# V projected for two heads at once, with 256 columns per product, in a hybrid attention and gating block

## What was changed

V is projected once for two heads: a V unit now covers two blocks of 128 rows and 256 columns (both heads), a quantum is two products of 256 columns, and the eviction writes both heads' V buffers. The phases in which a pair begins take 28 units (224 quanta), the others 12 (96). So the first stage has 28 units instead of 20, phase 0 then projects 12 for phase 1, phase 1 projects 28 for phase 2, and so on. In phases that project 12 units the last two steps take none. V lies in three buffers, all allocated from the start; the gating weights wst are loaded into one of the accumulator copies after the last transpose. The first stage's schedule allows 9 quanta a tile from tile 7 on, where it allowed 8 from tile 8 on, and takes a unit as soon as its own blocks are there.

```diff
-NPROJ = 20
+NPROJ = [28, 12, 28, 12, 28, 12, 28, 12]
+PROJ0 = [sum(NPROJ[:p]) for p in range(9)]
@@ quanta_of
+    total = 8 * NPROJ[p + 1]
-        if sum(max(0.0, (level + x) / 0.216) for x in want) < NQUANTA:
+        if sum(max(0.0, (level + x) / 0.216) for x in want) < total:
...
-    for x in want:
+    last = len(steps) - 1 - 2 * (NPROJ[p + 1] == 12)
+    for i, x in enumerate(want):
         owed += max(0.0, (high + x) / 0.216)
-        n = min(int(owed + 0.5), 8 - done % 8)
-        done = min(NQUANTA, done + n)
+        n = min(int(owed + 0.5), 8 - done % 8) if i < last else total - done
+        done = min(total, done + n)
@@ first_units
-    return [0, 1, 2, 8, 9, 10, 3, 11] + [12, 13, 14, 15] + [u for i in range(4, 8) for u in (i, 12 + i)]
+    return [0, 1, 2, 8, 9, 10, 3, 11] + list(range(12, 20)) + [u for i in range(4, 8) for u in (i, 12 + 2 * i, 13 + 2 * i)]
+
+def unit_blocks(u):
+    if u < 12:
+        return range(4 * (u % 8), 4 * (u % 8) + 4)
+    return range(2 * (u - 12), 2 * (u - 12) + 2)
@@ first_schedule
-        groups = max(0, (t - 2) // 4)
         ready = 0
-        while ready < NPROJ and (units[ready] % 4 + 4 * (4 <= units[ready] < 8 or units[ready] >= 16)) < groups:
+        while ready < NPROJ[0] and unit_blocks(units[ready])[-1] + 3 <= t:
             ready += 1
-        if t >= 8:
-            done = min(done + 8, 8 * ready)
+        if t >= 7:
+            done = min(done + 9, 8 * ready)
+def v_slots(pp):
+    return pp % 2, (1 if pp == 0 else 2)
+
+def v_slot(p):
+    return v_slots(p // 2)[1 - p % 2]
@@ buffers
-                V.append(sbuf(es1, "V%d" % b_, [128, NB, VW], BF16))
+            V3 = sbuf(es1, "V", [128, 3, NB, VW], BF16)
-            wst = sbuf(es1, "wst", [128, 8, 128], F32)
+            wst = fo[1][:].rearrange("p r e -> p (r e)")[:, 0:1024].rearrange("p (g t) -> p g t", g=8)
+        def v_out(p, u):
+            lo, hi = v_slots(p // 2)
+            t = unit_blocks(u)[0]
+            return V3[:, lo:hi + 1:hi - lo, t:t + 2, 0:128]
@@ sp_program
-            e.dma_start(out=wst[:], in_=wst_d.rearrange("g s t -> s g t")).then_inc(s_c2, 16)
+            e.wait_ge(s_xs, NB)
+            e.wait_ge(s_tp, NB)
+            e.dma_start(out=wst, in_=wst_d.rearrange("g s t -> s g t")).then_inc(s_c2, 16)
@@ quantum
-                    b4 = q // 2
-                    ht, lb = hT_blk((u - 12) * 4 + b4)
-                    for dc in range(4 * (q % 2), 4 * (q % 2) + 4):
-                        mm = e.matmul(bank(b)[:, b4 * 128:(b4 + 1) * 128], lhsT=ht[:, dc, lb * 128:(lb + 1) * 128],
-                                      rhs=wV[wi][:, dc, w0:w0 + 128], start=(dc == 0), stop=(dc == 7))
+                    b2 = q // 4
+                    ht, lb = hT_blk(unit_blocks(u)[b2])
+                    for dc in range(2 * (q % 4), 2 * (q % 4) + 2):
+                        mm = e.matmul(bank(b)[:, b2 * 256:(b2 + 1) * 256], lhsT=ht[:, dc, lb * 128:(lb + 1) * 128],
+                                      rhs=wV[wi][:, dc, :], start=(dc == 0), stop=(dc == 7))
@@ proj_evict (VectorE; ScalarE alike)
-                    e.tensor_copy(out=V[p % 2][:, vg * 4:(vg + 1) * 4, 0:128],
-                                  in_=bank(b).rearrange("p (b e) -> p b e", b=4)).then_inc(s_pev, 1)
+                    e.tensor_copy(out=v_out(p, u), in_=bank(b).rearrange("p (b h e) -> p h b e", b=2, h=2)
+                                  ).then_inc(s_pev, 1)
```

More of the change, by code:

```diff
@@ L39 @@
 SPAN = {128: 127, 256: 383, 512: 895}
-NQUANTA = 8 * NPROJ
 def head_steps(h):
@@ L102, in quanta_of @@
     done, owed, out = 0, 0.0, []
-    for x in want:
+    last = len(steps) - 1 - 2 * (NPROJ[p + 1] == 12)
+    for i, x in enumerate(want):
         owed += max(0.0, (high + x) / 0.216)
-        n = min(int(owed + 0.5), 8 - done % 8)
-        done = min(NQUANTA, done + n)
+        n = min(int(owed + 0.5), 8 - done % 8) if i < last else total - done
+        done = min(total, done + n)
         owed -= n
         out.append(done)
-    out[-1] = NQUANTA
     return out
@@ L227, in build_nc @@
             hT_oth = sbuf(es1, "hT_oth", [128, 8, NOWN * 128], BF16)
-            V, KT, QT, wQ, wK, wV = [], [], [], [], [], []
+            V3 = sbuf(es1, "V", [128, 3, NB, VW], BF16)
+            tri01 = sbuf(es1, "tri01", [128, 128], F32)
+            trim = sbuf(es1, "trim", [128, 128], BF16)
+            bias = sbuf(es1, "bias", [128, NBIAS], F32)
+            lamv = sbuf(es1, "lamv", [128, 4 * 64], F32)
+            junkp = sbuf(es1, "junkp", [128, 64], F32)
+            KT, QT, wQ, wK, wV = [], [], [], [], []
             for b_ in range(2):
-                V.append(sbuf(es1, "V%d" % b_, [128, NB, VW], BF16))
                 KT.append(sbuf(es1, "KT%d" % b_, [128, SEQ], BF16))
@@ L363, in evicted @@
         def evicted(p, u):
-            return NPROJ // 2 + NPROJ * (p - 1) + u + 1
+            return PROJ0[p] - NPROJ[0] // 2 + u + 1
+        def v_out(p, u):
+            lo, hi = v_slots(p // 2)
+            t = unit_blocks(u)[0]
+            return V3[:, lo:hi + 1:hi - lo, t:t + 2, 0:128]
         def full(eng, key):
@@ L434, in pool_program, with v_ones @@
             e = nc.gpsimd
-            def v_ones(b_):
-                e.memset(V[b_][:, :, 128:129], 1.0).then_inc(s_vones, 1)
-                e.memset(V[b_][:, :, 129:130], 0.0).then_inc(s_vones, 1)
+            def v_ones():
+                for i in range(3):
+                    e.memset(V3[:, i, :, 128:129], 1.0).then_inc(s_vones, 1)
+                    e.memset(V3[:, i, :, 129:130], 0.0).then_inc(s_vones, 1)
             def pair_weights(pp):
@@ L450, in gate_weights @@
                                 "(dc p) c -> p dc c", p=128)).then_inc(s_wh[n % NWB], 16)
-            v_ones(0)
+            v_ones()
             e.wait_ge(s_x[0], 16)
@@ L458, in pool_program @@
             e.wait_ge(s_htd, NOWN)
-            v_ones(1)
             pair_weights(1)
@@ L464, in pool_program @@
                 if n == FIRST[p] and p in (2, 4):
-                    e.wait_ge(s_proj, NPROJ * p)
+                    e.wait_ge(s_proj, PROJ0[p])
                     pair_weights(p // 2 + 1)
@@ L470, in pool_program @@
                     if step_weights == 0:
-                        e.wait_ge(s_proj, NPROJ * NH)
+                        e.wait_ge(s_proj, PROJ0[NH])
                     gate_weights(step_weights // 2, step_weights % 2)
@@ L507, in quantum @@
                     if q == 0:
-                        for t in range(4 * (u % 4), 4 * (u % 4) + 4):
-                            ht_done(e, t + NOWN * (4 <= u < 8 or u >= 16))
+                        for t in unit_blocks(u):
+                            ht_done(e, t)
                 elif q == 0:
@@ L535, in qk @@
                 if n == 0:
-                    e.wait_ge(s_pev, NPROJ // 2)
-                    e.wait_ge(s_pea, NPROJ // 2)
+                    e.wait_ge(s_pev, NPROJ[0] // 2)
+                    e.wait_ge(s_pea, NPROJ[0] // 2)
                 elif n == FIRST[p]:
@@ L559, in pv_block @@
                         e.wait_ge(s_oc[ob], g)
-                    mm = e.matmul(reg, lhsT=P[n % NP][:, m, i * 128:(i + 1) * 128], rhs=V[p % 2][:, NOWN * which + j, :],
+                    mm = e.matmul(reg, lhsT=P[n % NP][:, m, i * 128:(i + 1) * 128], rhs=V3[:, v_slot(p), NOWN * which + j, :],
                                   start=first, stop=False, skip_group_check=True)
@@ L566, in pv @@
                 if n == 0:
[L567 to L570, removed]
+                    e.wait_ge(s_vones, 6)
+                elif n == FIRST[p] and p % 2 == 0:
+                    e.wait_ge(s_pev, evicted(p, 27))
                 if which and i_d >= 0:
@@ L588, in pe_program @@
                     quantum(0, k)
-            for k in range(sched[-1], NQUANTA):
+            for k in range(sched[-1], 8 * NPROJ[0]):
                 quantum(0, k)
@@ L622, in pe_program @@
             e.wait_ge(s_exp, NSTEPS)
-            e.wait_ge(s_pev, evicted(NH - 1, NPROJ - 1))
+            e.wait_ge(s_pev, evicted(NH - 1, 11))
             e.wait_ge(s_wsb, 1)
@@ L719, in proj_evict @@
                 else:
-                    vg = u - 12
-                    ins = e.activation(out=V[0][:, vg * 4:(vg + 1) * 4, 0:128],
-                                       in_=bank(4 + i % 4).rearrange("p (b e) -> p b e", b=4), func=AF.Copy)
+                    ins = e.activation(out=v_out(0, u), in_=bank(4 + i % 4).rearrange("p (b h e) -> p h b e", b=2, h=2),
+                                       func=AF.Copy)
                 ins.then_inc(s_pea, 1)
@@ L739, in act_program @@
                 done = units
-            for k in range(done, NPROJ):
+            for k in range(done, NPROJ[0]):
                 if k % 2:
@@ L853, in proj_evict @@
                 b = 7
-                e.wait_ge(s_proj, NPROJ * p + u + 1)
+                e.wait_ge(s_proj, PROJ0[p] + u + 1)
                 if p == 0:
@@ L938, in dve_program @@
             e.wait_ge(s_c2, 80)
```

(2 more changed lines are left out.)

## The computation

```python
h = rms_norm(x, norm_g)                                   # (4, 4096, 1024)
q, k, v, z_a, u, vb, z_b, g_a, g_b = split(h @ w_in)      # each 1024 columns
# 8 heads; q and k: two maps of 64 columns each; v: 128 columns per head
s = einsum('bqhmd,bkhmd->bhmqk', q_block, k) * 64**-0.5
s = where(causal, s - slopes * dist, NEG_INF)
p = softmax(s)
a = p[:, :, 0] - lam * p[:, :, 1]
o = einsum('bhqk,bkhe->bqhe', a, v)
o = rms_norm(o, subln_g, 1e-5) * (1 - lam_init)
y_a = o * silu(z_a)
y_b = spatial_gating(gelu(u), gelu(vb), ...) * silu(z_b)
x = x + (sigmoid(g_a) * (y_a @ w_a) + sigmoid(g_b) * (y_b @ w_b)) @ w_out
y = rms_norm(x, final_g)
```

## The kernel as it stood

| what | value |
|---|---|
| time, median of 3 runs | 1346.15 us (1327.28 to 1462.93) |
| the profiled execution's own time | 1326.86 us |
| its span, slowest core | 1325.8 us (all cores 1319.5 to 1325.8) |
| mean granted TensorE clock | 0.974 to 0.977 |
| TensorE busy | 1233.2 us (93%) |
| ScalarE busy | 711.5 us (54%) |
| VectorE busy | 565.3 us (43%) |
| L560, weighted sum, 3192 products | 278.7 us busy |
| L544, scores, 1060 products | 181.3 us busy |
| L521, K and Q, 768 products | 77.3 + 73.5 + 72.4 us busy |
| L527, V, 2048 products | 74.5 + 74.1 us busy |
| TensorE idle before the transposes of the first stage | 35.6 us |

### Its profile

One profiled execution on the slowest core, in us unless ns is written; L12 is line 12 of the kernel. 1 busy time (PEld: TensorE's weight loads), 2 busy tenths in 40 slices (PEclk: granted clock), 3 DMA queues, 4 the chain that ended last, 5 costly groups with the idle time before them and its releaser, 6 DMA issues.

```text
span 1325.8 us, 27351 instructions; the slowest of 8 cores (1319.5 to 1325.8 us)
## 1 busy us (share of the span) xinstructions
PE 1233.2 (93%) x9886; PEld 682.6 (51%) x9886; DVE 565.3 (43%) x1041; ACT 711.5 (54%) x1131; POOL 133.4 (10%) x184
## 2 busy tenths in 40 slices
PE   3689999999999999999998979999999999999997
PEld 2364575575565566465473634444555444444443
DVE  5763224224223323423435467830347412233367
ACT  5767787777777777676664564333333211111144
POOL 1001001002001002001111150010000001101000
PEclk9899999999999999999999968999999999999999
DMA  9932000004000003000000090234244205265024
GB/s 251 293 90 34 1 2 2 1 2 49 1 2 2 2 1 39 12 1 2 1 2 1 2 125 4 32 44 53 33 107 85 49 1 64 64 128 64 1 80 175
DMA packets 64193, 63.05 MB, mean 48 GB/s; under 512 B 2880, under 2 KB 53440, under 8 KB 64064
## 3 DMA queue, kind: packets, MB, share of 16 engines
q0 software_dynamic: 49920, 25.17, 15.5%
q1 hardware_dynamic: 14144, 36.12, 8.4%
HBM read 78.06 MB, written 8.39 MB: 65 GB/s over the span
## 4 chain that ended last, share of the span: by engine, by line
PE 82%; ACT 6%; DVE 4%; issue 4%; DMA 2%; POOL 1%; SPq 1%; ACTq 0%; DVEq 0%; POOLq 0%
PE psall L618 29%; PE psall L560 13%; PE psall L521 13%; PE psall L527 9%; PE psall L544 9%; ACT sb_P L756 5%; PE psall L686 4%; PE psall L635 3%; DMA sb_xt<-x 2%; POOL sb_P L477 1%; DVE sb_KT L861 1%; PE psall L493 1%; SPq L406 1%; PE psall L661 1%; PE psall L651 1%
## 5 line engine op out<-in xcount | busy, mean ns | idle before, releaser
L756 ACT ACTIVATE sb_P<-psall,sb_bias 128x256 bf16<-128x256 f32 (+3 forms) x696 | 498.4, 748 | 206.7 <-PE psall L544 203.0
L560 PE MATMUL psall<-sb_V,sb_P 128*128 128x130 bf16 x3192 | 278.7, 223 | 41.0 <-ACT sb_P L756 23.6
L618 PE MATMUL psall<-sb_hT_own,sb_wh 128*128 128x512 bf16 x1280 | 294.5, 379 | 0.0
L560 PEld LDWEIGHTS psall<-sb_V,sb_P 128*128 128x128 bf16 x3192 | 207.9, 98 | 125.8 <-issue 84.7
L618 PEld LDWEIGHTS psall<-sb_hT_own,sb_wh 128*128 128x128 bf16 x1280 | 123.3, 98 | 139.9
L544 PE MATMUL psall<-sb_QT,sb_KT 64*128 64x512 bf16 (+3 forms) x1060 | 181.3, 340 | 0.8 <-ACT sb_V L721 0.8
L783 ACT ACTIVATE sb_tA<-psall 128x512 bf16<-128x512 f32 x96 | 57.3, 597 | 219.4 <-PE psall L618 219.3
L477 POOL TENSOR_TENSOR sb_P<-sb_P,sb_trim 128x256 bf16<-128x256 bf16 x128 | 90.2, 705 | 603.2 <-ACT sb_P L756 603.1
L864 DVE CAST sb_V<-psall 128x512 bf16<-128x512 f32 x58 | 40.1, 691 | 161.5 <-PE psall L527 161.5
L544 PEld LDWEIGHTS psall<-sb_QT,sb_KT 64*128 64x128 bf16 x1060 | 50.8, 93 | 89.2 <-issue 47.9
L861 DVE CAST sb_KT<-psall 128x512 bf16<-128x512 f32 x63 | 43.5, 690 | 111.1 <-PE psall L521 111.1
(11 more groups left out here) (119 smaller groups left out, 1009.5 us busy)
## 6 DMA issues: line engine op xcount, KB each, us to landing
sb_xt<-x SPq DMA_DIRECT2D x32, 512.0 KB, 14.1
sb_wh<-w_in POOLq DMA_DIRECT2D x24, 512.0 KB, 11.4
sb_o_n<-x SPq DMA_DIRECT2D x8, 512.0 KB, 10.4
sb_YA<-x SPq DMA_DIRECT2D x8, 512.0 KB, 10.9
out<-sb_o_n SPq DMA_DIRECT2D x16, 256.0 KB, 2.1
out<-sb_YA SPq DMA_DIRECT2D x16, 256.0 KB, 2.2
sb_wK<-w_in POOLq DMA_DIRECT2D x4, 512.0 KB, 8.4
sb_wQ<-w_in POOLq DMA_DIRECT2D x4, 512.0 KB, 12.7
```

What stands on the lines that cost most here:

```text
L560: mm = e.matmul(reg, lhsT=P[n % NP][:, m, i * 128:(i + 1) * 128], rhs=V[p % 2][:, NOWN * which + j, :], start=first, stop=False, skip_grou ...
L618: mm = e.matmul(bank(b), lhsT=wt[:, dc, c4 * 128:(c4 + 1) * 128], rhs=srcT[:, dc, tg * 512:(tg + 1) * 512], start=(dc == 0), stop=(dc == 7))
L756: ex = e.activation(out=P[n % NP][:, :, a:b], in_=S[:, :, a:b], func=AF.Exp, scale=0.125, bias=bias[:, col:col + 1])
```

## On the chip

Change in run time: +1.1%.

| what | before | after |
|---|---|---|
| median time | 1327.53 us | 1341.51 us |
| ratio after / before | | 1.0108 (95% interval 1.0094 to 1.0123) |
| span of core 5 | 1324.2 us | 1338.0 us |
| TensorE busy, slowest core of each | 1233.2 us | 1237.9 us |

A forecast was written before the change was run, and what follows sets the result against it. TensorE was taken to bound the kernel where the change acts. Terms -4 - 14 + 5 + 10 + 1 = -2 us, and another -4 us from slack between transposes, took 1327 to about 1321 us, range 1306 to 1338.

The forecast's parts named there:

- The step that failed: attention: Attention of the heads: 64 fewer quanta at 0.22 us save 14 us, wide V products about 4, waits give back 5.
- The term for the thin phases: Heads with 96 quanta: steps level with the exponentials, waits cost 4 us over four heads; thinner last projection phase 1 us.
- a term that the forecast put at nothing: Attention phases with 224 quanta: no extra cost named beyond about 0.22 us a quantum.
- The width: V projection: half the matmuls at twice the width save 0.01 us a quantum in 384 quanta, about 4 us.
- the 10 us: First stage, loading and transposing: 64 more quanta, 4 us hidden in the load-bound start, first scores 10 us later.
- the 4 us of slack: First stage: transposes leave some slack that the finer V units may use, another -4 us.
- The strongest way to the other side: Thin heads: TensorE waits on each exponential, its clock falls, some 20 us over four heads, 1342 us; slower given 0.07.

## Review

### Why the prediction was wrong

The forecast was 1321 us, 6 us less than before, in a range of 1306 to 1338 us; the kernel took 1341.5 us, 1.1% more.

**The main cause.** The change moved 64 quanta of projection (0.22 us of TensorE each, worked off between the steps of a phase, that is of a head) out of attention into the first stage, and attention gave nothing back for them. On one core the first scores came 10.8 us later, TensorE was busy 12.4 us less in attention and idle 13.6 us more, so attention took 708.0 us for 706.8. Most of the loss comes from how the quanta were laid over the steps. Changing only that layout, with the change otherwise kept, took the kernel from 1.0108 to 0.9958 of the time before, about 20 us. The same layout given to the kernel before took off 0.8%, about 10 us. So some 9 of the 14 us are what the uneven layout costs the changed kernel more than the old one, the clock falls that come with it included, and some 5 us (0.9958 against 0.9921) are left as the price of the change itself.

**The step that failed: attention.** The forecast took 64 x 0.22 = 14 us off attention for the quanta that leave it and 4 us for the wide products, and gave back 5 us for thin phases (those with 96 quanta where there were 160), 13 us less in all. It measured 1.2 us more. The term for the thin phases was near: the four got 50.3 us shorter where 256 quanta at 0.22 us are 56.3, so they gave back 6.0 us. The wide products brought nothing of their 4 us. The largest part is a term that the forecast put at nothing: the three fat phases (224 quanta) got 51.4 us longer where 192 quanta are 42.2, 9.2 us too much. On cores that kept full clock in these phases, before and after, it is 7.4 us. With the 4 us of the width and 1.0 us of the thin phases these 9.2 us are the miss of 14 us in attention. The forecast treated TensorE's time there as a sum and took the quanta as spread evenly over the steps. Read from the schedule function, two things break that.

- *All phases are lumpy, the fat ones most.* No step may cross the boundary of a unit of 8 quanta. 160 quanta in 80 steps are two a step and four steps a unit, which fits. 224 are 2.8 a step, and the running remainder gives runs such as 7, 1, 4, 3, 1, 5. A step with many quanta keeps ScalarE without scores, and TensorE waits for the exponential soon after. (At one step of 7 quanta ScalarE stood still for 2.8 us; a wait of 1.4 us for the emptying of the projection bank came first, and this one place stayed as it was in the even layout.) Laid out evenly, phases 1 and 3 took 3.8 us less each, and TensorE's waits for exponentials over phases 0 to 6 fell from 29.1 us in the changed kernel to 10.9 us.
- *The thin phases run dry.* The search for the level of filling starts at zero, which is too high for 96 quanta, so in phases 0 and 2 they are used up after 57 of 80 steps. The rest is paced by ScalarE: two steps in 2.35 us in the trace. There 23 idle TensorE products, 5.2 us of work, cost 0.4 us. Letting the level go below zero took 2.7 and 2.8 us off phases 0 and 2 and brought the kernel to 1.0069. The 5 us of the forecast for thin phases came out near, but it took them for waits that any layout would have; 5.7 of the 6.0 us went with this one number.

**The width: right mechanism, even less than said.** The forecast of 0.01 us a quantum, 4 us in all, was too high. In the first stage a narrow V quantum took 0.224 us and a wide one 0.219. With narrow products put back the ratio to the kernel before was 1.0125 against 1.0108 with the layout as changed, and 0.9957 against 0.9958 with the even one. The busy time of the V products fell by 13.5 us, from 148.6 to 135.1, but this is no time of the kernel. A product of 128 columns is counted with 220 ns and the next starts 56 ns after it, so a group's last product overlaps the work behind it, and fewer and longer groups show less busy time for the same work: with narrow products put back it was 137.7 us.

**The first stage: the 10 us right, the 4 us of slack not there.** The first scores were forecast 10 us later and came 10.8 us later on one core (95.9 to 106.7 us). The further 4 us hoped for from slack between the transposes did not show: on the slowest core TensorE was busy without a gap from 57 to 107 us, so nothing was left to hide in. That is 4.8 us of the miss.

**The strongest way to the other side: present, but the smaller part.** It was a falling clock in the thin phases, for 20 us. The granted clock does fall to 0.50 at the starved ends, and the changed kernel spent more of attention there: the median core had half clock for 17.1 us from the first scores to the end of phase 6, where it was 6.8 us before. The cores of one execution tell what that costs. Summed over the shortest time of each phase, each from a core that kept full clock in it, this stretch is 662.9 us in the changed kernel and 664.0 us before; the median cores took 669.0 and 666.7 us. So the falls cost about 6.1 us after and 2.6 us before, an estimate of 3.5 us of the 14 for the clock. The time ended near the 1342 us of that forecast, but for the most part by waits instead.

**What stays open.** Where the 5 us of the change itself lie was not isolated. With even layouts the first scores of one core are 10.3 us later (107.5 for 97.2) and its attention is 8.0 us shorter (688.1 for 696.1), so 64 quanta still bring only little more than half of their 14.1 us; phases 0 and 2 stay at 92 to 95 us, where their steps with one quantum are near ScalarE's pace. How much of the 20 us is due to the fat and how much to the small phases was read from one core's trace, not tried apart, and neither was how much of it is the clock.

### What to carry to other kernels

When work is spread as filler between the steps of another engine, moving some of it saves its own time only if the steps it leaves stay above the other engine's pace and the steps it joins stay even; read the filler per step from the schedule before adding up busy time. A planner tuned for one amount of filler should be looked at again for any other amount: its lower bound and its rounding to units cost more here (20 us) than the change could bring even by its forecast (6 us). Merging matmuls changed nothing here, where their start-to-start time was already in proportion to their columns (56 ns for 128, 109 ns for 256); a group's busy time, which fell by 13.5 us, did not show that.

### What was not expected of the hardware

With a new weight load for each, products of 128 columns followed each other at 56 ns and those of 256 columns at 109 ns, 53 ns for 128 further columns, which leaves 3 ns a product for all else: weight loads of 128 columns were hidden even at 128 moving columns. And each short fall of the clock is cheap, but they add up: on one core the fall that reached into phase 3 made it 123.1 us instead of 121.3, and over attention the falls cost the median core about 6 us (an estimate from the cores that kept full clock).
